# Value products in two column tiles by pairs of heads, and four of five search counts on ScalarE

### Which function is being tuned?

```python
# 8 index heads of 64; 8 query heads of 64 over 2 key/value heads; CHUNK = 64, topk = 256
logits = relu(einsum('bqhd,bld->bqhl', qi, ki))
index = einsum('bqhl,bqh->bql', logits, wi)
index = where(kpos // CHUNK <= qpos // CHUNK, index, -inf)
top_val, sel = top_k(index, topk)
s = einsum('bqkgd,bqnkd->bqkgn', qg, k[sel]) * hd ** -0.5
o = einsum('bqkgn,bqnkd->bqkgd', softmax(s), v[sel])
ao = o * silu(ag)
```

### What was edited?

The query heads are laid in pairs (one of each key/value head). The value product takes 64 value columns as the stationary operand and the transposed probabilities (128 queries) as the moving one; the two heads of a pair write partitions 0 to 63 and 64 to 127 of one bank. The result is therefore transposed: ScalarE copies it out, TensorE turns it back in four transposes (two for the sample) at the start of the second index stage after it, and the division by the sums follows that. Four buffers instead of two hold transposed probabilities, tiles of up to 512 keys keep four heads in flight instead of three, and a value step covers a pair of heads, after the odd one. Four of the five counts become a ScalarE activation with the function Sign whose values are summed; VectorE turns the sum into a count and corrects the threshold after the last reduction of a head's scores. The first correction begins with the first heads. One row block of a late weight, the second cached-key block, and the load of the final gain are moved to other places in the order.

```diff
 def held_heads(t):
-    return 3 if keys_of(t) <= BW + P else 2
+    return 2 if keys_of(t) > BW + P else 3 if keys_of(t) > BW else 4

 def attention_order(t):
     ...
     for h in range(heads):
-        for g in groups:
-            order.append(("turn", h, g))
-            if last:
-                order.append(("value", *last))
-            last = (h, g)
+        order += [("turn", h, g) for g in groups]
+        upto = min(heads, h + 3 if h % 2 else h + 2)
+        order += [("exp", x, 0) for x in range(exps, upto)]
         ...
+        if h % 2 and len(groups) > 1:
+            order += [("value", h // 2, g) for g in groups]
+        elif h % 2:
+            values.append(("value", h // 2, 0))
+        elif values:
+            order.append(values.pop())

 # TensorE
             def index(t):
                 ...
+                if t >= 2:
+                    turn_back(t - 2)
+            def turn_back(t):
+                wait_drained(pe, ("attended", t))
+                turn_rows(("back", t), oT, heads_of(t) // 2)
             ...
                         for j, (blk, rows) in enumerate(groups_of(t)[n]):
-                            mm = pe.matmul(of(("attended", t))[:, h * HD:(h + 1) * HD],
-                                           pT[group_no[t, h, n] % 2][0:rows, j, :],
-                                           v_sb[0:rows, blk, kv * HD:(kv + 1) * HD],
-                                           start=(blk == 0), stop=last)
+                            for kv in range(KVH):
+                                mm = pe.matmul(of(("attended", t))[half_rows(kv), h * P:(h + 1) * P],
+                                               v_sb[0:rows, blk, kv * HD:(kv + 1) * HD],
+                                               place_of[t, 2 * h + kv, n][0:rows, j, :],
+                                               start=(blk == 0), stop=last)

 # ScalarE
+            def count_signs(t, i):
+                ...
+                act.wait_ge(aimed, aimed_no(t, i))
+                act.activation(work[:, 0:n], idx_of(t)[:, 0:n], ACT.Sign, bias=above, scale=-1.0, accum_out=signs)\
+                   .then_inc(signs_summed, 1)
+            def copy_attended(t):
+                ...
+                act.copy(oT[:, 0:n], of(key)[:, 0:n]).then_inc(*drains(key))

 # VectorE
             def search(t, i):
-                step(dve.tensor_scalar(work[:, 0:n], idx_of(t)[:, 0:n], above, None, ALU.is_gt, ALU.add, accum_out=seen))
-                step(dve.tensor_scalar(now, seen, -AIM, None, ALU.add))
+                if i < COUNTS - 1:
+                    dve.wait_ge(signs_summed, (COUNTS - 1) * no + i + 1)
+                    step(dve.tensor_scalar(now, signs, -0.5, n / 2 - AIM, ALU.mult, ALU.add))
+                else:
+                    step(dve.tensor_scalar(work[:, 0:n], idx_of(t)[:, 0:n], above, None, ALU.is_gt, ALU.add,
+                                           accum_out=seen))
+                    step(dve.tensor_scalar(now, seen, -AIM, None, ALU.add))
                 ...
             def attend(t):
                 ...
-                key = ("attended", t)
-                wait_filled(dve, key)
-                dve.tensor_tensor(ao[:, 0:heads * HD]...)
                 if t not in (NT - 2, SAMPLE):
                     finish_choice(t + 1)
+                ...
+                key = ("back", t)
+                wait_filled(dve, key)
+                dve.tensor_tensor(ao[:, 0:heads * HD]...)
```

More of the change, by code:

```diff
@@ L110, in held_heads @@
 def held_heads(t):
-    return 3 if keys_of(t) <= BW + P else 2
+    return 2 if keys_of(t) > BW + P else 3 if keys_of(t) > BW else 4
 def attention_order(t):
     scores = lambda h: [("score", h, c) for c in range(len(chunks_of(t)))]
[L118 to L122, removed]
+    groups, heads, held = range(len(groups_of(t))), heads_of(t), held_heads(t)
+    order, exps, values = [step for h in range(held) for step in scores(h)] + [("exp", 0, 0)], 1, []
     if t + 2 < TILES:
@@ L148, in attention_order, with searching, reduce_order, counted_order @@
             order += [("between", *item) for item in RETAINED[t, h]]
-    return order + [("value", *last)]
+        if h % 2 and len(groups) > 1:
[4 more added lines that the diff above has]
+            order.append(values.pop())
+    return order + values
+def searching(t):
+    return t != SAMPLE and searched(t + 1)
+AFTER_TURN = {**{i: ("search", i, 0) for i in range(COUNTS)}, COUNTS: ("keep", 0, 0), COUNTS + 1: ("complete", 0, 0)}
+def reduce_order(t):
+    order, held, ends = [], held_heads(t), (len(groups_of(t)) - 1, len(chunks_of(t)) - 1)
+    for kind, h, c in attention_order(t):
+        order.append((kind, h, c))
+        if searching(t) and (kind, h, c) == ("score", 0, ends[1]):
+            order.append(("begin", 0, 0))
+        if searching(t) and h in (AFTER_TURN if kind == "turn" and c == ends[0] and h + held >= heads_of(t) else ()):
+            order.append(AFTER_TURN[h])
+        if searching(t) and kind == "score" and c == ends[1] and h - held in AFTER_TURN:
+            order.append(AFTER_TURN[h - held])
+    return order
+def counted_order(t):
+    order = []
+    for kind, h, g in copy_order(t):
+        order.append((kind, h, g))
+        if searching(t) and kind == "turn" and g == len(groups_of(t)) - 1 and h < COUNTS - 1:
+            order.append(("count", h, 0))
+    return order
 def copy_order(t):
@@ L200 @@
 WARM = 4
-FIRST_TURN = {0: (2, "iq"), NT - 1: (8, "rq")}
+FIRST_TURN = {0: (2, "iq"), NT - 1: (KD - 1, "rq")}
 SMALL = 28 + 2 * TILES
@@ L358, in hybrid_stream_step @@
         drop8 = sb("drop8", [P, 8])
-        found = sb("found", [P, 17])
+        found = sb("found", [P, 18])
         (total, squares, mean, var, dev, above, slope, flattest, steepest, seen, over, over_was, far, move, gap,
-         any_far, left) = (found[:, i:i + 1] for i in range(17))
+         any_far, left, signs) = (found[:, i:i + 1] for i in range(18))
         bias = sb("bias", [P, NK], BF16)
@@ L366, in hybrid_stream_step, with turned_places @@
         pT = [sb(f"pT{i}", [P, 4, P]) for i in range(2)]
+        pT += [sb(f"pT{2 + i}", [P, 4, P], at=[where_slots + ((i + 1) * SLOTS - 1) * w_bytes + (KD - 1) * BW * 4])
+               for i in range(2)]
+        oT = pT[1][:].rearrange("p j n -> p (j n)")
+        def turned_places(t):
+            size = max(len(group) for group in groups_of(t))
+            if t == SAMPLE:
+                wide = [buf[:, size * P * i:size * P * (i + 1)].rearrange("p (j n) -> p j n", n=P)
+                        for buf in (idx, work) for i in range(2)]
+                return [buf[:, 0:size, :] for buf in pT[0:2]] + wide
+            return [buf[:, size * i:size * (i + 1), :] for buf in pT for i in range(4 // size)]
         low = sb("low", [P, AH, 3])
@@ L448, in hybrid_stream_step @@
         guessed = sem("guessed")
+        aimed = sem("aimed")
+        signs_summed = sem("signs_summed")
         far_ready = sem("far_ready")
@@ L476, in hybrid_stream_step @@
         fg_in = sem("fg_in")
+        R_BANK = {"q": 5, "k": 6, "v": 2, "kv": 3, "out": 4, "turn_q": 0, "turn_k": 1, "scores": 7}
         uses = [0] * NB
@@ L507, in take_attention @@
             take(("attended", t), NB - 1)
+            if t == SAMPLE:
+                take(("back", t), R_BANK["out"])
         def take_rows(t):
@@ L533, in hybrid_stream_step @@
             take(("turn_aq", "A", t), among=NB - 3 if t == SAMPLE else NB - 1)
+            if t:
+                take(("back", t - 1), among=NB - 3 if t == SAMPLE else NB - 1)
         take_attention(SAMPLE)
         base_r = list(uses)
-        R_BANK = {"q": 5, "k": 6, "v": 2, "kv": 3, "out": 4, "turn_q": 0, "turn_k": 1, "scores": 7}
         base_o = [b + TILES for b in base_r]
@@ L600, in hybrid_stream_step, with wait_place, aimed_no @@
         for t in range(TILES):
[L601 to L616, removed]
+            places = turned_places(t)
+            turned = [step[1:] for step in attention_order(t) if step[0] == "turn"]
+            for i, (h, g) in enumerate(turned):
+                place_of[t, h, g] = places[i % len(places)]
+                was = turned[i - len(places)] if i >= len(places) else None
+                frees[t, h, g] = was and (t, was[0] // 2, was[1])
+            values = [step[1:] for step in attention_order(t) if step[0] == "value"]
+            for step in values[:-1]:
+                v += 1
+                value_no[(t, *step)] = v
+        def wait_place(eng, t, h, g):
+            if frees[t, h, g]:
+                eng.wait_ge(value_done, value_no[frees[t, h, g]])
+            elif t:
+                wait_filled(eng, ("back", t - 1))
+        def aimed_no(t, i):
+            return COUNTS * len([x for x in range(t) if searched(x)]) + i + (t != SAMPLE)
         def last_index(t):
@@ L630, in turned_heads @@
             heads = of(key)[half_rows(a), :].rearrange("p (j n) -> p j n", n=P)
-            return heads if t != SAMPLE else heads[:, :, 0:DEC]
```

(110 more changed lines are left out.)

34 lines of the change are left out of this document (11 added, 23 removed).

### What did one profiled run look like?

How to read it: one execution, slowest core, us unless ns; L and a number is a source line. 1 busy time by engine, 2 the same in 40 slices (tenths; PEclk the granted TensorE clock), 3 DMA queues, 4 the chain that set the end, 5 groups by cost and what they waited for, 6 DMA issues and landing times.

```text
span 829.7 us, 12299 instructions
## 1 busy us (share of the span) xinstructions
PE 766.2 (92%) x4167; PEld 641.8 (77%) x4167; DVE 484.5 (58%) x1188; ACT 337.0 (41%) x759; POOL 168.0 (20%) x361
## 2 busy tenths in 40 slices
PE   6899989899999898997999999999999999999993
PEld 5688868787878788877788887888788688888882
DVE  6543687979797897889756332323465533332244
ACT  6555565757575665667462111111245210101110
POOL 1332314131302113020203211222240111100111
PEclk9998999999999999999999999999999999999997
DMA  9620030303022010031446112222576632333431
GB/s 295 210 85 23 25 116 16 115 10 103 19 77 79 9 65 29 26 83 46 136 163 156 64 66 70 70 70 70 162 230 194 181 95 90 106 101 126 126 102 38
DMA packets 36863, 79.80 MB, mean 96 GB/s; under 512 B 13712, under 2 KB 14880, under 8 KB 35536
## 3 DMA queue, kind: packets, MB, share of 16 engines
q1 hardware_dynamic: 29968, 59.81, 23.1%
q0 software_dynamic: 6416, 19.31, 7.4%
q10 hardware_dynamic: 432, 0.09, 0.1%
HBM read 58.67 MB, written 20.53 MB: 95 GB/s over the span
## 4 chain that ended last, share of the span: by engine, by line
PE 56%; DVE 22%; DMA 6%; ACT 6%; issue 6%; POOL 2%; DVEq 0%; SPq 0%; ACTq 0%; POOLq 0%
PE bank L909 40%; DVE probs L1781 3%; PE bank L928 3%; DVE work L1632 3%; DMA xT<-turned_x 3%; DVE w_lo L1526 2%; PE bank L1086 2%; PE bank L941 2%; PE bank L1075 2%; DMA turned_x<-xT 1%; DMA stage<-in_w_out 1%; PE bank L1011 1%; DVE idx L1613 1%; DVE work L1667 1%; DVE top L1665 1%
## 5 line engine op out<-in xcount | busy, mean ns | idle before, releaser
L909 PE MATMUL bank<-w_hi,xT 128*128 128x512 f32 (+1 forms) x1040 | 335.9, 392 | 6.8 <-DVE xT L1559 4.0
L909 PEld LDWEIGHTS bank<-w_hi,xT 128*128 128x128 f32 x1040 | 194.6, 190 | 50.7 <-DMA xT<-turned_x 4.8
L909 PE MATMUL bank<-w_lo,xT 128*128 128x512 f32 (+1 forms) x520 | 200.5, 386 | 0.0
L909 PEld LDWEIGHTS bank<-w_lo,xT 128*128 128x128 f32 x520 | 99.0, 190 | 17.2
L1086 PE MATMUL bank<-v_sb,pT 128*128 128x64 f32 x648 | 87.9, 272 | 6.5 <-ACT pT L1334 6.3
L1086 PEld LDWEIGHTS bank<-v_sb,pT 128*128 128x128 f32 x648 | 81.8, 193 | 11.3 <-ACT pT L1334 10.6
L909 PE MATMUL bank<-w_hi,mT 128*128 128x512 f32 x256 | 82.9, 397 | 1.6 <-DVE w_lo L1526 1.6
L1334 ACT COPY pT<-bank 128x384 f32<-128x384 f32 (+3 forms) x108 | 50.7, 476 | 74.2 <-PE bank L1075 72.7
L1075 PE MATMUL bank<-ident,probs 128*128 128x128 f32 (+1 forms) x284 | 47.6, 280 | 17.9 <-ACT probs L1323 17.6
L909 PEld LDWEIGHTS bank<-w_hi,mT 128*128 128x128 f32 x256 | 48.1, 188 | 14.4 <-DVE w_lo L1526 3.2
L1323 ACT ACTIVATE probs<-probs,low 128x128 f32<-128x128 f32 (+7 forms) x60 | 47.9, 799 | 27.0 <-DVE low L1781 27.0
(11 more groups left out here) (231 smaller groups left out, 1246.1 us busy)
## 6 DMA issues: line engine op xcount, KB each, us to landing
xT<-turned_x SPq DMA_DIRECT2D x34, 512.0 KB, 4.0
stage<-in_w_in SPq DMA_DIRECT2D x40, 256.0 KB, 2.8
turned_x<-xT SPq DMA_DIRECT2D x9, 1024.0 KB, 5.2
xin<-in_x_prompt SPq DMA_DIRECT2D x16, 256.0 KB, 3.9
y_row<-in_x_prompt SPq DMA_DIRECT2D x16, 256.0 KB, 5.3
stage<-in_w_out SPq DMA_DIRECT2D x16, 256.0 KB, 3.0
out<-y_row POOLq DMA_DIRECT2D x16, 256.0 KB, 2.4
early<-in_w_in SPq DMA_DIRECT2D x3, 1024.0 KB, 6.8
```

Source lines behind the costliest of these rows:

```text
L909: mm = pe.matmul(out, (lo if which == 2 else hi)[:, k, :], (w_lo if which == 1 else w_hi)[slot][:, k, 0:width], start=(i == 0), stop=(i == ...
```

### What were the times without the change?

| | before |
|---|---|
| time, median of 3 (us) | 830.8 (829.52 to 831.72) |
| profiled execution, span (us) | 829.7 |
| mean granted TensorE clock, share of full speed | 0.985 |
| PE busy (us, share) | 766.2 (92%) |
| DVE busy | 484.5 (58%) |
| ACT busy | 337.0 (41%) |
| POOL busy | 168.0 (20%) |
| chain that ended last, by engine | PE 56%, DVE 22%, DMA 6%, ACT 6%, issue 6%, POOL 2% |

### Faster or slower?

Slower: a run takes 0.51% more time than it did.

| | before | after |
|---|---|---|
| time, median of 6 runs each (us) | 831.62 (829.52 to 833.68) | 836.05 (831.81 to 839.24) |
| ratio to before | | 1.0051, 95% interval 1.0026 to 1.0075 |
| profiled execution, span (us) | 829.7 | 833.9 |
| mean granted TensorE clock | 0.985 | 0.98 |

The change makes the kernel 0.5% slower. The page of after: busy times by engine, shares of the chain that ended last, and the largest group of value products (L1147 now) and the transposes of the probabilities (L1134 now). The last line shown is the value products of before.

What follows compares the result with a forecast made beforehand. In the attention stretches TensorE and VectorE were taken to limit in turn. Gains of 5, 4, 3.5, 2.5, 2, 3 and 1 us minus 4 us of turning back were summed to about 16 us: 815 us, 8 times in 10 between 803 and 829.

Steps and rivals of the forecast that it cites:

- The products shrink by half: Value products, 648 records, about 68 us of TensorE: about 34 us go if halves run side by side, some 6 us back.
- the tiles that TensorE limits: Tiles before the last searched one gain 4, 3.5, 2.5 and 2 us, the sample's 3 us, from less TensorE time.
- moving the counts: Last searched tile: the count, about 1.4 us a head, leaves VectorE for ScalarE at two hand-overs; 5 us gained.
- The turn back: At tile starts, nine tiles with four transposes and a ScalarE copy in front: about 4 us lost, some hidden.
- The strongest way to the other side: Halves do not overlap; turn back and ScalarE's counts lengthen every head: 836 us; slower by over 0.3% given 0.12.
- The sum: Gains of 5, 4, 3.5, 2.5, 2, 3 and 1 us by stretches, minus 4 us of turning back: about 16 us.

### Why was the prediction wrong?

The forecast was 815 us (803 to 829) and faster at 0.80; measured were 836.05 us against 831.62, slower by 0.5%. Two things were wrong: one step made the kernel slower, and the gain from shorter products that should have outweighed any such step did not come. The main cause of the measured loss is one step of VectorE's order that the forecast did not look at. VectorE ends a tile's search by twice taking out the eight largest of the index values that are left (MAX8 and MATCH_REPLACE8). The first removal was put behind the split of the turned index queries, for which VectorE has to wait. The removal costs 2.0 to 3.0 us a tile, and it then ended on the way into the next index stage. With only that step put back ahead of the wait, the kernel took 826.82 us, 0.44% less than the kernel before that ran beside it (ratio 0.9956, 0.9933 to 0.9978); against the whole change's ratio of 1.0051 that is 0.95% or 7.9 us less. Of the 20 us between the forecast (16 less than before) and the measurement (4.4 more), this step explains 7.9; the rest is gain that did not come. TensorE's wait for VectorE in the index stages fell with it from 10.9 to 1.9 us.

That VectorE stands still with work behind the wait is in the trace: 6.10 us idle ahead of the split in the tile where it idled longest, then the removal. The Trainium skill says in Perfetto Trace Analysis, section Tensor Engine Instruction, that VectorE, ScalarE and GpSimd are strict FIFO. By that, later work cannot fill such a gap, and the trace agrees: moved ahead, the same removal took up part of it, and 3.81 us of idle time were left in that tile.

Point by point:

- *The products shrink by half, less a little for changing between array forms.* Right. Sixteen records held TensorE 1.02 us where they had held it 1.68 us, so all 648 hold it about 41 us, an estimate, where the forecast's terms leave 40. Their busy time fell from 87.9 to 50.7 us. The Trainium skill, TensorEngine Tiling (Array Packing), section Theoretical Speedup, gives up to 2 times for a dimension of 64 or less; here it was 1.6 times with the changes of form included.
- *That this TensorE time comes off the tiles that TensorE limits (4, 3.5, 2.5 and 2 us, and 3 us in the sample's).* Wrong, and this is the step of the sum that failed. Its ground was that TensorE was busy 33.5 of 37 us there. Leaving out two thirds of the products in the kernel before cut them from 87.9 to 44.1 us busy and saved 0.3%, at the edge of the noise (ratio 0.9971, 0.9942 to 1.0000). TensorE then waited 20 us longer for exponentials and for copies of the probabilities, and its mean granted clock from 55 to 440 us fell from 0.99 to 0.94. A high busy share was no sign of the limit: each head is a ring from score over reduction, exponential, transposes and copy back to the next score, and a faster product mostly lets TensorE arrive earlier at a wait. The heads show it too: with the removal early and all counts on VectorE as before, the heads of tiles 3 to 6 (blocks of 128 queries with 512 to 896 keys) took 0.4 us less, 2.0 more, 1.6 less and 1.0 less than before, against 2, 2.5, 3.5 and 4 us less in the forecast.
- *That moving the counts is worth 5 us in the last searched tile.* Wrong. In the whole change the last searched tile's heads and the sample's together became 1.0 us shorter, where 5 and 3 us were forecast. With the removal early, four counts on ScalarE took 826.82 us and all five on VectorE took 826.91 us. In the traces the large tiles are shorter with the counts on ScalarE (36.2 against 38.0 us for the heads of tile 5) and the small ones longer (31.0 against 27.8 us for tile 3), since ScalarE waits for each corrected threshold with other work behind it. Its copies of projected rows come later as well: TensorE's score products wait 5.1 us for them with the counts on ScalarE, and 0.4 us with all counts on VectorE.
- *The turn back costs some 4 us.* Rather too small, as far as the trace tells: TensorE's waits for the copy sum to 3.2 us, and four transposes take about 0.4 us a tile, over 6 us in all. No run took it out, so what it costs in the time is not shown.
- *The strongest way to the other side: halves that do not overlap, and longer heads, 836 us.* That the time came out at 836.05 us is luck: the halves overlap. Making neighbouring products fall on the same half, in the kernel with the removal early, raised the products by 9.9 us busy and the time by 3.8 us.
- *The sum.* Its terms add up to 21 us, less 4 is 17 and not 16; beside the miss this is nothing.

What stays open is how the products' lost gain divides between the longer waits and the slower clock that followed them. It is open too what gives the 0.44% that the kernel gains with the removal early. Leaving out two thirds of the products there as well changed nothing (825.75 us, ratio 0.9952), and the other parts of the new order, more heads in flight, values by pairs and the moved weights and keys, were not tried one by one.

### What carries over to other kernels?

Before giving a gain to an engine that is 90% busy, look at what each of its short waits is for, and leave most of its work out in one run: here that saved only 0.3%, so the work was not the limit. When a change rebuilds the order of several engines, go through each engine's queue at the stage boundaries and ask of every moved instruction which wait now stands ahead of it; one small step behind a wait was worth more (0.95%) than all the rest of the change gained (0.44%). Work that needs nothing new belongs ahead of a wait in an in-order queue, where it fills the idle time.

### What did the runs show of the hardware?

In after, and in the run with two thirds of the old products left out, gaps of 2.5 to 3 us were followed by the lower clock level (1.2 instead of 2.4 GHz) on TensorE. In after, with 2.93 us idle ahead, four transposes took 1.11 us instead of 0.65, and the granted clock from 184.3 to 191.1 us was 0.56:

```profile
180.31 0.65 PE L1134 MATMUL bank<-ident,probs 128*128 128x128 f32 x4
...
184.36 1.11 PE L1134 MATMUL bank<-ident,probs 128*128 128x128 f32 x4 [2.93 <-ACT probs L1386]
```

```profile
184.30:191.10 6.80, 6.74 (x45) 5.62 (x47) 2.85 (x9) 3.70 (x10) 2.61 (x6) 0.56 0.08 25
```

So less work on TensorE went with a slower rest of its work: with two thirds of the products left out, the mean granted clock from 55 to 440 us was 0.94 in the old kernel and 0.93 in the one with the early removal, where 0.99 and 0.97 were granted with all products. The Trainium skill says in TensorE: Matmul & The Clock Gate, Part 1, that the throttled state is the default and activity releases it; these rows agree with that.

Records of the two column halves in alternation took less time than the same records with each half in one run: 32 records held TensorE 1.90 us in alternation (366.61 to 368.51 with the removal early) and 2.50 us in runs (380.19 to 382.69 in the run with neighbouring products on the same half). Even in runs this is less than the 3.36 us of the old form, four times 0.84. Whether the halves overlapped there too or each record cost less by itself is not shown; its weight load, of 64 columns instead of 128, took 141 to 142 ns in the mean instead of 193.
